# A transformer block computed tile by tile, its second tile woven into the expert rounds that follow

## The edit

The first block becomes a generator `first(t)` for one tile. Tile 0 runs ahead of the expert rounds; tile 1 is put among the first eight, ahead of the mixer of tile 1. Every weight of the first block but `w_ada` is loaded once for each tile. The up projection has the tokens as the stationary operand and the weights as the moving one, and its result is transposed by TensorE; the last two gate columns of tile 0 are kept for the convolution of tile 1. The modulation vectors become columns, applied as the transposed tile leaves PSUM. Tile 1's buffers lie in the last five rows of the gather ring, so the gathers have nine rows until its first block has ended.

```diff
-PACE = (296.0, 216.3, 243.3)
+NH = 9
...
-    "dn": (D_FF, [(0, 512)]),
+    "wo": (512, [(0, 512), (512, 512)]),
+    "dn": (D_FF, [(0, 512), (512, 512)]),
...
+    def first(t):
+        put("norm", f"x{t}")
+        yield 3.0
+        put("hT", f"x{t}")
+        yield 3.0
+        yield from projection(("win", t), (t,))
+        put("pm", t)
+        yield 4.0
+        put("aqk", t)
+        yield 4.0
+        put("py", t)
+        yield 3.0
+        yield from attention(("a1", t), 4, 6.0 + 3.0 * t)
+        put("fold", 0)
+        put("cat", t)
+        yield 2.0
+        yield from projection(("wo", t), (t,))
+        put("norm", f"y{t}")
+        yield 3.0
+        put("add", f"y{t}")
+        yield 3.0
+        put("norm", f"f{t}")
+        yield 3.0
+        put("hT", f"f{t}")
+        yield 3.0
+        for ch in range(12):
+            if ch < 11:
+                put("upm", ch, t)
+            if ch:
+                put("up", ch - 1, t)
+            yield 8.0
+        put("fold", 1)
+        yield from projection(("dn", t), (t,))
+        put("norm", f"g{t}")
+        yield 3.0
+        put("add", f"g{t}")
+        yield 3.0
...
-    def together(until, total, *slow):
-        first, spent = at[0], 0.0
-        for gen in slow:
-            for units in gen:
-                spent += units or 1.0
-                upto(min(until, first + int((until - first) * spent / total)))
+    def together(until, dense):
+        first, spent, total = at[0], 0.0, sum(units for _, units in dense)
+        for part, units in dense:
+            steps.extend(part)
+            spent += units
+            upto(min(until, first + int((until - first) * spent / total)))
         upto(until)
...
-    together(16 + 32 * 7, PACE[0], c00, hybrid(1), choose(1, 0))
+    together(16 + 32 * 7, dense[n + 1:] + pieces(first(1), hybrid(1), choose(1, 0)))
...
+        free, done_first, ring = deque(range(NH)), False, {}
+        for s in steps:
+            if s == ("add", "g1"):
+                free.extendleft(reversed(range(NH, NG)))
+                done_first = True
+            elif s[0] in "uv" and len(s) == 5:
+                i = free.popleft()
+                free.append(i)
+                past = [g for g in ring if ring[g][0] == i]
+                ring[s] = (i, 16 * (len(past) + 1), past[-1] if past else None)
...
+            def upm(ch, t):
+                b, ps = take(("upm", ch, t), "act")
...
+                    for k in range(4):
+                        ins = pe.e.matmul(ps, hTB[:, 4 * g + k, :], slot[sl][:, k, :], start=(g == 0 and k == 0),
+                                          stop=(g == 1 and k == 3))
...
+            def up(ch, t):
+
+                ready(("upm", ch, t))
+                b, ps = take(("up", ch, t), "vec")
+                for i in range(4):
+                    ins = pe.e.transpose(ps[:, 128 * i:128 * i + 128], upb[ch % 2][:, 128 * i:128 * i + 128], ident)
+                ins.then_inc(full[b], 1)
```

More of the change, by code:

```diff
@@ L58, in ada @@
             yield
+            if i not in (0, 4):
+                put("total", i - 1)
             put("ada", i, 1)
[L60 to L68, removed]
+            if i not in (0, 4):
                 put("finish", i - 1)
+            if i == 3:
+                put("total", 3)
+                put("finish", 3)
             yield
+        put("total", 11)
+        put("finish", 11)
+        yield
     def projection(name, tiles):
@@ L92, in order @@
     put("start")
+    mods = ada()
+    next(mods)
     put("columns")
-    mods = ada()
     for _ in range(6):
         next(mods)
[L97 to L104, removed]
-    put("angles")
[L106 to L139, removed]
+    now = first(0)
+    next(now)
+    next(mods)
+    put("angles")
+    for n, _ in enumerate(now):
+        if n % 2 or n > 11:
+            next(mods, None)
+        if n == 27:
+            put("late")
     def hybrid(t):
-        if t:
-            put("norm", "h1")
+        put("norm", f"h{t}")
         yield 3.0
@@ L214, in upto, with pieces @@
             at[0] += 1
-    def together(until, total, *slow):
-        first, spent = at[0], 0.0
-        for gen in slow:
+    def pieces(*gens):
+        n, found = len(steps), []
+        for gen in gens:
             for units in gen:
-                spent += units or 1.0
-                upto(min(until, first + int((until - first) * spent / total)))
-        upto(until)
[L224 to L229, removed]
-        pass
-    c00 = choose(0, 0)
-    while ("pick", 0, 0, 0, 6) not in steps:
-        next(c00)
-    together(16 + 32 * 7, PACE[0], c00, hybrid(1), choose(1, 0))
+                found.append((steps[n:], units or 1.0))
+                del steps[n:]
+            found.append((steps[n:], 0.0))
+            del steps[n:]
+        return found
+    def together(until, dense):
[4 more added lines that the diff above has]
+            upto(min(until, first + int((until - first) * spent / total)))
+        upto(until)
+    for _ in hybrid(0):
+        pass
+    dense = pieces(choose(0, 0))
+    n = next(n for n, (part, _) in enumerate(dense) if ("pick", 0, 0, 0, 6) in part)
+    for part, _ in dense[:n + 1]:
+        steps.extend(part)
+    together(16 + 32 * 7, dense[n + 1:] + pieces(first(1), hybrid(1), choose(1, 0)))
     upto(16 + 32 * 8)
-    together(16 + 32 * 15, PACE[1], mla(0), choose(0, 1))
+    together(16 + 32 * 15, pieces(mla(0), choose(0, 1)))
     upto(16 + 32 * 16)
-    together(16 + 32 * 23, PACE[2], mla(1), choose(1, 1))
+    together(16 + 32 * 23, pieces(mla(1), choose(1, 1)))
     upto(16 + 32 * 24)
@@ L327, in program @@
         row = [gring[:, D * i:D * (i + 1)] for i in range(NG)]
[L329 to L334, removed]
+        accs = [gring[:, 512 * i:512 * i + 512] for i in range(2)]
+        post = [gring[:, D * i:D * (i + 1)] for i in (1, 2)]
+        cw = gring[:, 3 * D:3 * D + 128]
+        cw2 = gring[:, 3 * D + 128:3 * D + 256]
@@ L335, in program @@
+        crow = gring[0:8, 3 * D + 256:3 * D + 384]
+        ones = gring[:, 3 * D + 384:3 * D + 512]
         cT8 = small[:, 0:8]
         cact = small[:, 12:20]
[L337 to L346, removed]
+        gates = late[1:3]
+        fb = gring[:, NH * D:]
+        proj = fb[:, 0:2560]
+        qT = fb[:, 2560:3328].rearrange("p (b s) -> p b s", b=6)
+        kT = keep[:, 2688:4224].rearrange("p (b s) -> p b s", b=6)
+        uproj = [keep[:, 4224:4480], proj[:, 0:256]]
@@ new lines, in program @@
+        vproj = [keep[:, 4480:5248], proj[:, 1792:2560]]
+        cat = [h[t][:, 0:512] for t in range(2)]
+        mixT = [h[t][0:64, 512:1024] for t in range(2)]
+        gT = fb[:, 0:2816].rearrange("p (j s) -> p j s", j=22)
+        conv = [fb[:, 2816 + 256 * i:3072 + 256 * i] for i in range(4)]
+        ybuf = fb[:, 3840:4864]
+        upb = [ybuf[:, 512 * i:512 * i + 512] for i in range(2)]
+        gbuf = [keep[:, 5248 + 260 * i:5508 + 260 * i].rearrange("p (j s) -> p j s", j=2) for i in range(3)]
@@ L376, in counted @@
             return {s: n for n, s in enumerate((s for s in steps if s[0] in kinds), 1)}
-        norm_n = {s[1]: n for s, n in counted(("xnorm", "norm")).items() if s[0] == "norm"}
-        h_n = {s[1]: n for n, s in enumerate((s for s in steps if s[0] == "mod" or (
-            s[0] == "norm" and (s[1][0] in "hcm" or s[1][:3] == "fin"))), 1)}
+        norm_n = {s[1]: n for s, n in counted(("norm",)).items()}
+        h_n = {s[1]: n for n, s in enumerate(
+            (s for s in steps if s[0] == "norm" and s[1][0] not in "yg"), 1)}
         x_n = {s[1]: n for s, n in counted(("add",)).items()}
@@ L408, in program @@
                 loads.append((s, 1))
[L409 to L414, removed]
+            elif s[0] == "pm":
+                loads.append((s, 4 + s[1]))
+            elif s[0] == "upm":
+                loads += [((*s, g), 2) for g in range(2)]
         w_at, w_before, tally = {}, {}, [0] * NW
@@ L521, in total @@
                 pe.wait_ge(ada_read, 2 * i + 2)
-                pe.e.matmul(ps, ones, accs[i % 2], start=True, stop=True).then_inc(full[b], 1)
+                if i in (4, 5, 10, 11):
+                    pe.e.matmul(ps, ones, accs[i % 2], start=True, stop=True).then_inc(full[b], 1)
+                    return
+                for j in range(4):
+                    ins = pe.e.matmul(ps[:, j:j + 1], accs[i % 2][:, 128 * j:128 * j + 128], ones[:, 0:1], start=True,
+                                      stop=True)
+                ins.then_inc(full[b], 1)
             def hturn(name, *_):
@@ L576, in tensor_engine @@
             pe.read = 0
-            def pool():
-                pe.wait_ge(l_pool, 64)
-                for t in range(2):
-                    ready(("mm", ("win",), 0, t))
-                for g in range(4):
-                    b, ps = take(("pm", g))
-                    for si in range(2):
-                        ins = pe.e.matmul(ps[0:64, 0:256], proj[:, si, 64 * g:64 * g + 64], poolB[:, si, g, :],
```

(177 more changed lines are left out.)

389 lines of the change are left out of this document (173 added, 216 removed).

## What the kernel has to compute

```python
def first_block(x, c, positions, w_ada, b_ada, ...):
    mod = silu(c) @ w_ada + b_ada
    sh_m, sc_m, gt_m, sh_f, sc_f, gt_f = split(mod)
    h = rms_norm(x, g_pre_mix) * (1 + sc_m) + sh_m
    y = mixing_sublayer(h, cos, sin, w_in, w_pool, b_pool, pool_scale, w_out)   # causal
    x = x + gt_m * rms_norm(y, g_post_mix)
    h = rms_norm(x, g_pre_ffn) * (1 + sc_f) + sh_f
    y = conv_ffn(h, w_up, conv_w, conv_b, w_down)     # conv over three tokens, gelu gate
    return x + gt_f * rms_norm(y, g_post_ffn)

def second_block(x, ...):
    for i in range(2):
        h = rms_norm(x, attn_norm[i])
        x = x + (even_mixer if i % 2 == 0 else mla_mixer)(h, ...)
        x = x + peer_ffn(rms_norm(x, ffn_norm[i]), ...)
    return rms_norm(x, final_norm)

def peer_ffn(h, w_q, sub_keys, u_tab, v_tab):
    ...
    expert = take_along_axis(cand_idx, pos)           # 8 heads x 16 experts for each token
    act = gelu(einsum('thkd,td->thk', u_tab[expert], h))
    return einsum('thk,thkd->td', softmax(top_s) * act, v_tab[expert])
```

## Where the time went without the edit

| | |
|---|---|
| time, median of 3 runs | 2211.36 us (2210.05 to 2224.37) |
| profiled execution: its time, its span | 2216.61 us, 2214.8 us |
| TensorE busy | 1673.0 us, 76% |
| VectorE busy | 1353.3 us, 61% |
| GpSimd busy | 1154.8 us, 52% |
| moved by DMA | 720.81 MB, mean 325 GB/s |
| expert gathers | 536.94 MB, 63.3% of the DMA engines' time |
| other transfers (weights) | 182.85 MB, 23.2% |

### One profiled run, no edit

The page is one execution under the profiler, slowest core; times in us unless marked ns, Lnnn a source line. Parts: engine busy times, 40 slices in busy tenths (PEclk is TensorE's granted clock), DMA queues, the critical chain, the costliest instruction groups (busy, mean ns, idle before and its releaser), DMA issues.

```text
span 2214.8 us, 15894 instructions
## 1 busy us (share of the span) xinstructions
PE 1673.0 (76%) x4674; PEld 848.8 (38%) x4674; DVE 1353.3 (61%) x3250; ACT 379.3 (17%) x913; POOL 1154.8 (52%) x1028
## 2 busy tenths in 40 slices
PE   3997999988368778875786787669778885666566
PEld 1465886445124334432343333224344332222122
DVE  6554431133797566698545669965565897656654
ACT  1022000012012122211122222111222211101111
POOL 0000000000477456665755767776678677777775
PEclk9978999986788988997897999889999998888998
DMA  9851654282799988997999999999999999999997
GB/s 346 290 181 57 209 181 161 67 317 96 265 380 336 398 317 316 402 405 266 383 402 368 351 402 406 404 347 395 396 391 365 405 355 345 377 395 409 408 406 319
DMA packets 254484, 720.81 MB, mean 325 GB/s; under 512 B 24518, under 2 KB 49598, under 8 KB 253886
## 3 DMA queue, kind: packets, MB, share of 16 engines
q0 software_dynamic: 147456, 536.94, 63.3%
q1 hardware_dynamic: 106942, 182.85, 23.2%
HBM read 718.66 MB, written 1.05 MB: 325 GB/s over the span
## 4 chain that ended last, share of the span: by engine, by line
PE 44%; DVE 18%; POOL 16%; DMA 10%; issue 7%; ACT 3%; SPq 1%; DVEq 0%; ACTq 0%; POOLq 0%
POOL gring L1582 16%; PE PS L567 15%; PE PS L749 7%; DMA gring<-in_peer_v_dram,sel_idx 7%; PE PS L679 7%; PE PS L750 6%; DVE gring L1427 5%; PE PS L506 3%; PE PS L652 2%; DVE xs L1446 2%; DMA wring<-in_hyb_w_in_dram 2%; PE PS L616 2%; PE PS L633 1%; DMA gring<-in_peer_u_dram,sel_idx 1%; DMA wring<-in_w_ada_dram 1%
## 5 line engine op out<-in xcount | busy, mean ns | idle before, releaser
L1582 POOL DMA_INDIRECT gring<-in_peer_u_dram,sel_idx x512 | 578.9, 1131 | 784.8 <-DVE sel_g L1420 575.4
L749 PE MATMUL PS<-gring,diags 128*128 128x512 f32 x768 | 471.2, 699 | 421.3 <-ACT diags L981 248.9
L1427 DVE CUSTOM_DVE_ANT_0 gring<-gring,hs 128x1024 f32<-128x1024 f32 x512 | 616.5, 1221 | 219.8 <-DMA gring<-in_peer_u_dram,sel_idx 218.7
L1582 POOL DMA_INDIRECT gring<-in_peer_v_dram,sel_idx x512 | 575.6, 1124 | 257.6 <-issue 146.4
L750 PE MATMUL PS<-gring,diags 128*128 128x512 f32 x768 | 443.3, 662 | 0.0
L567 PE MATMUL PS<-wring,hTs 128*128 128x512 f32 (+3 forms) x968 | 411.8, 575 | 15.4 <-DMA wring<-in_hyb_w_in_dram 8.6
L749 PEld LDWEIGHTS PS<-gring,diags 128*128 128x128 f32 x768 | 146.9, 214 | 646.7 <-issue 340.0
L567 PEld LDWEIGHTS PS<-wring,hTs 128*128 128x128 f32 x968 | 180.4, 195 | 226.9 <-issue 223.1
L750 PEld LDWEIGHTS PS<-gring,diags 128*128 128x128 f32 x768 | 165.3, 215 | 221.6 <-issue 221.6
L981 ACT ACTIVATE diags<-consts,acts 128x128 f32<-128x128 f32 x384 | 136.7, 394 | 359.5 <-PE PS L750 318.9
L1446 DVE SCALAR_TENSOR_TENSOR xs<-gring,acts,xs 128x1024 f32<-128x1024 f32 x128 | 164.4, 1284 | 31.2 <-DMA gring<-in_peer_v_dram,sel_idx 25.5
(11 more groups left out here) (181 smaller groups left out, 1119.6 us busy)
## 6 DMA issues: line engine op xcount, KB each, us to landing
wring<-in_peer_w_q_dram SPq DMA_DIRECT2D x32, 1024.0 KB, 14.1
wring<-in_w_ada_dram SPq DMA_DIRECT2D x24, 1024.0 KB, 9.8
wring<-in_w_up_dram SPq DMA_DIRECT2D x44, 512.0 KB, 5.1
wring<-in_hyb_w_in_dram SPq DMA_DIRECT2D x20, 1024.0 KB, 10.3
wring<-in_w_in_dram SPq DMA_DIRECT2D x10, 1024.0 KB, 8.4
wring<-in_w_down_dram SPq DMA_DIRECT2D x10, 1024.0 KB, 5.1
wring<-in_hyb_w_out_dram SPq DMA_DIRECT2D x8, 1024.0 KB, 21.4
gring<-in_peer_u_dram,sel_idx POOLq DMA_INDIRECT x512, 6.9
```

The lines of the kernel that those rows point to most:

```text
L749: pe.e.matmul(ybank[0], d, row[i % NG][:, 0:512], start=first, stop=last)
L1427: e.tensor_tensor_reduce(row[i % NG], row[i % NG], h[t], 1.0, 0.0, ALU.mult, ALU.add, acts[:, c:c + 1]).then_inc(dotted, 1)
L1582: gp.e.indirect_dma_start(out=row[i % NG], out_offset=None, in_=table, in_offset=bass.IndirectOffsetOnAxis(ap=sel_idx[:, c:c + 1], axis=0) ...
```

## A guess before measuring

TensorE bounds the path up to the first gather at 576 us, the DMA engines after it. An earlier start of -140 us and +134 us of traffic give -6; 10 us of idle time allowed: 2215 us, range 2155 to 2275.

## On the chip

The edit cost 6.8% of the run time.

The kernel became slower: 2358.65 us (2344.16 to 2374.89, 10 runs) against 2209.81 us for the kernel before, measured beside it. The ratio is 1.0677, 95% interval 1.0641 to 1.0713.

A forecast was written before the change was run, and what follows sets the result against it.

The forecast's parts named there:

- the price of the work put among the rounds: Expert rounds taking in tile 1's first block: 134 us for weights read twice, plus 10 us new idle time on DMA engines.
- The first gather: End of the TensorE-bound first part: some 150 us leave, about 10 return as transposes; start near 436 us, 140 earlier.
- The price of the second reading: First-block weights loaded again while DMA engines are full: 71 us for up weights, 63 us for the other 24.1 MB.
- TensorE's added work: First eight expert rounds: four projections of one tile add 155 us on TensorE; 10 us of new DMA idle time allowed.
- The nine rows: Gather ring in the first eight rounds: nine rows instead of fourteen, counted into the 10 us of new DMA idle time.
- The way to the faster side: Woven rounds: added weights fill the 8 to 12 per cent left free, some 50 of 134 us cost nothing; about 2160 us.

## Afterwards

### Why the prediction was wrong

The prediction was 2215 us, 2155 to 2275; the measured time is 2358.65 us.

The main cause: weaving the second tile's first block into the expert rounds hid none of it. Run by itself ahead of the rounds it takes 237 us, and the rounds then 393 us to the start of their 228th gather; woven, the two take 697 us, 67 more than one after the other. With the same split by tiles but no weaving the kernel took 2272.27 us. Against the kernel before, measured beside each, the change loses 149 us and the unwoven split 69: the weaving stands for 80 us of the loss, the split by tiles for the other 69.

The step that failed is the price of the work put among the rounds. The prediction charged 134 us for reading the weights a second time and 10 us for all that TensorE has to do more, 144 together. The rounds grew by 298 us: TensorE's busy time in them by 233 and its idle time by 65. Leaving three quarters of the second reading out gained nothing measurable. So the two terms were wrong in opposite directions, and TensorE's, the larger error, decided.

- **The first gather.** Predicted: near 436 us, 140 us earlier than 576. It came at 419 us, 157 earlier. The passes were counted rightly; this step was a little too careful. Some 10 of the 17 us are one reading: the up projection of both tiles was put at 145 us, and the trace of the kernel before has 154.9. The 38.0 us read for the second half of the down projection belong to the first; the second took 37.8, which changes nothing.
- **The price of the second reading.** Predicted: 134 us, because the DMA engines are full in the rounds. With three quarters of that traffic taken away the kernel took 2354.23 us, no less within the noise, and the rounds 695 us in place of 697. The DMA engines were the limit of those rounds before the change (share 0.96). They were not after it (0.80), so the rate of the full engines could not price it.
- **TensorE's added work.** Predicted: 155 us more for it, to be taken up by idle time but for 10 us. That is the term that should have carried the sum. The 155 us were too few, since they count four projections alone: run by itself, tile 1's first block holds TensorE for 202.8 us. Woven, TensorE's busy time in the rounds rose by 233 us: 168 for the four projections (82.0 for up, 47 or so for the input and output one, 38.7 for down), 28 because the diagonal matmuls of the experts became slower (184.3 us for 305 passes before, 212.7 for 301 after), and the rest for attention and transposes (the times of groups overlap a little, so these parts are rough). And its idle time of 111 us was not there to be used: it grew to 176. With three quarters of the four projections' passes left out the kernel took 2277.5 us, 81 less.
- **Why idle time was not used.** Every engine walks one list of steps. A chunk of the up projection goes from TensorE to ScalarE, VectorE, ScalarE, and only behind it ScalarE makes the next diagonal matrices, for which TensorE waits, and for whose matmuls the ring of gathered rows waits. GpSimd's wait for TensorE rose from 42 to 227 us. TensorE's own wait for the diagonal matrices rose only from 93.7 to 114.9 us: those waits were there before, and the new work did not fit into them. That this chain, and no full engine, holds the rounds is argued from the trace and from one run: with three quarters of both the passes and the weight traffic left out they still took 591 us, TensorE busy for 67% of it and the DMA engines for 0.79. No kernel with another order of these steps was run, so how much a better order would bring stays open.
- **The nine rows.** While tile 1's first block runs, its buffers take five of the fourteen rows of the gather ring; the prediction counted this into its 10 us. With fourteen rows throughout the kernel took 2343.68 us, and GpSimd waited for TensorE just as long (242.7 us). What little there is lies in the handover of the five rows at the end of that block, where the DMA engines stood still for 22 us: with it smoothed the kernel took 2338.66 us, 20 less.
- **The way to the faster side** (2160 us, if the added weights filled the free 8 to 12 per cent of the DMA engines): the weights did cost nothing, but the time was lost elsewhere. The reason given does not hold either: over the whole of the woven rounds the DMA share before was 0.96, which leaves some 4 per cent free, and the weights cost nothing in rounds whose share had fallen to 0.80.
- **Later rounds.** They took 1256 us in the profiled execution of the change, 1240 before, 1219 with the split but no weaving. The change does nothing there; why they differ was not followed up.

The Trainium skill, "Perfetto Trace Analysis", section "Optimization Strategy", says that where the most-contended engine changes over time, interleaving the regimes may help. Here it did not: the TensorE stretch and the DMA stretch, interleaved, took 697 us against 630 us apart.

Why the split costs: together the two tiles had their first block done at 441 us; one after the other they need 284 + 237 = 521. Of the 80 us, 24 are TensorE's busy time (387.1 us and 208.0 + 202.8), and 56 its idle time, which doubles from 54 to 110 us. The norms and hand-offs of one tile no longer lie behind the matmuls of the other: its wait for norms rises from 14.1 to 38.1 us.

### What to carry to other kernels

When work moves into a stretch that another resource limits, price the stretch anew for every engine: the busy time that comes in plus the idle time that is there now, in the order of the list. Idle time that an engine spends waiting inside a chain of engines need not be room for more work; here 111 us of it grew to 176. Before weaving, run the same split unwoven: the sum of the two stretches is the time that weaving has to beat.

### What was not expected of the hardware

35 MB of weight traffic could be taken out of the woven rounds without moving one busy time of the rounds by more than a third of a microsecond; there a DMA share of 0.80 left slack.

The same diagonal matmuls of the experts held TensorE for 0.60 us a pass before (184.3 us for 305 passes) and for 0.71 us after (212.7 us for 301); with the split but no weaving it was 0.60 again (180.3 us for 299). On the chain of waits of the kernel after, a pair soon after idle time takes 1.71 us, and a pair behind eight steady passes 0.86 us, half:

```profile
500.96 1.71 PE PS L778 x2
502.67 1.49 PE PS L779 x2
504.16 3.43 PE PS L607 x8
507.59 0.86 PE PS L778 x2
```

That fits the clock's two levels, 1.2 and 2.4 GHz. The granted clock, as a share of full speed, was 0.50 from 499 to 501 us, right behind 5.86 us in which TensorE was idle, and 1.00 from 504.16 to 509.31 us. Over the rounds it was 0.86 before and 0.83 after, and 0.70 from 440 to 500 us, where TensorE was busy for 24.8 of 60 us. The Trainium skill, "TensorE: Matmul & The Clock Gate", section "What's actually happening", says that the clock is held back by default and that activity releases it; by that rule, the trace agrees. So waits in a woven list are likely paid twice: once as idle time, and again in the matmuls behind them. The 28 us by which the diagonal matmuls grew are the second payment, as far as the clock is their cause, which no run here shows by itself.
